# The two read-back expert results of a token are added on VectorE and GpSimd before TensorE takes them into its bank

**Trace summary.** How to read it: one execution, slowest core, us unless ns; L and a number is a source line. 1 busy time by engine, 2 the same in 40 slices (tenths; PEclk the granted TensorE clock), 3 DMA queues, 4 the chain that set the end, 5 groups by cost and what they waited for, 6 DMA issues and landing times.

```text
span 864.0 us, 10063 instructions
## 1 busy us (share of the span) xinstructions
PE 849.6 (98%) x4044; PEld 687.3 (80%) x4044; DVE 568.5 (66%) x716; ACT 427.8 (50%) x429; POOL 128.9 (15%) x126
## 2 busy tenths in 40 slices
PE   8999999999999999999999999999999999999996
PEld 6888888888888678888875988888888678888863
DVE  4542434356755889999976636425666699999947
ACT  4433232353522378888875131122214388888860
POOL 2400000011400223234220000000000223223210
PEclk9999999999999999999999999999999999999999
DMA  9983313113359399999969422220257699999953
GB/s 339 363 353 98 98 50 97 49 49 98 101 202 399 93 381 347 379 344 352 331 228 395 185 98 98 98 97 1 98 203 284 203 391 337 360 334 343 330 218 149
DMA packets 80835, 193.86 MB, mean 224 GB/s; under 512 B 8249, under 2 KB 8437, under 8 KB 80656
## 3 DMA queue, kind: packets, MB, share of 16 engines
q1 hardware_dynamic: 67344, 159.46, 51.2%
q0 software_dynamic: 13440, 33.69, 10.6%
HBM read 178.95 MB, written 30.43 MB: 242 GB/s over the span
## 4 chain that ended last, share of the span: by engine, by line
PE 92%; DVE 5%; ACT 1%; DMA 1%; issue 0%; SPq 0%; ACTq 0%
PE ps L497 62%; PE ps L884 9%; PE ps L582 3%; PE ps L827 3%; PE ps L653 2%; PE ps L556 2%; PE ps L638 2%; PE ps L855 1%; DVE xt_lo L1820 1%; DVE w_lo L1382 1%; PE ps L588 1%; PE ps L870 1%; PE ps L742 1%; PE ps L735 1%; DMA arena<-in_x_sample 1%; PE ps L514 1%
## 5 line engine op out<-in xcount | busy, mean ns | idle before, releaser
L1382 DVE TENSOR_TENSOR w_lo<-arena,w_hi 128x2048 fp32r<-128x2048 f32 x100 | 229.5, 2297 | 124.5 <-ACT w_hi L1067 123.1
L1067 ACT ACTIVATE w_hi<-arena 128x2048 fp32r<-128x2048 f32 x100 | 191.5, 1915 | 158.2 <-PE ps L497 150.6
L497 PE MATMUL ps<-w_hi,xt_hi 128*128 128x512 f32 x480 | 192.5, 401 | 0.0
L497 PE MATMUL ps<-w_hi,xt_lo 128*128 128x512 f32 x480 | 187.5, 391 | 0.0
L497 PE MATMUL ps<-w_lo,xt_hi 128*128 128x512 f32 x480 | 187.2, 390 | 0.0
L497 PE MATMUL ps<-xt_hi,w_hi 128*128 128x512 f32 (+1 forms) x336 | 125.6, 374 | 0.0
L497 PE MATMUL ps<-xt_hi,w_lo 128*128 128x512 f32 (+1 forms) x336 | 124.1, 369 | 0.0
L497 PE MATMUL ps<-xt_lo,w_hi 128*128 128x512 f32 (+1 forms) x336 | 124.0, 369 | 0.0
L497 PEld LDWEIGHTS ps<-w_hi,xt_lo 128*128 128x128 f32 x480 | 90.1, 188 | 19.2
L497 PEld LDWEIGHTS ps<-w_lo,xt_hi 128*128 128x128 f32 x480 | 90.3, 188 | 17.7
L497 PEld LDWEIGHTS ps<-w_hi,xt_hi 128*128 128x128 f32 x480 | 90.3, 188 | 17.4
(11 more groups left out here) (247 smaller groups left out, 1054.1 us busy)
## 6 DMA issues: line engine op xcount, KB each, us to landing
arena<-in_moe_w_gu SPq DMA_DIRECT2D x64, 1024.0 KB, 16.3
arena<-in_moe_w_down SPq DMA_DIRECT2D x32, 1024.0 KB, 17.2
arena<-in_mlstm_w_in SPq DMA_DIRECT2D x16, 1024.0 KB, 6.9
arena<-in_conv_w_in SPq DMA_DIRECT2D x12, 1024.0 KB, 11.5
expert_out<-ln_b POOLq DMA_DIRECT2D x8, 1024.0 KB, 13.7
arena<-expert_out SPq DMA_DIRECT2D x16, 512.0 KB, 7.6
arena<-in_mlstm_w_out SPq DMA_DIRECT2D x4, 1024.0 KB, 5.0
x_of_experts<-arena SPq DMA_DIRECT2D x8, 512.0 KB, 10.2
```

The lines of the kernel that those rows point to most:

```text
L497: ins = pe.matmul(out, a, b, start=first and n == 0, stop=last and n == 2)
L1067: act.activation(w_hi[:, parity, :], raw(slot), ACT.Copy).then_inc(s_hi, 1)
L1382: dve.tensor_tensor(w_lo[:, parity, :], raw(slot), w_hi[:, parity, :].bitcast(F32), ALU.subtract).then_inc(s_lo, 1)
```

**Timings so far.**

| what | before |
|---|---|
| timed runs, median | 870.86 us |
| the profiled execution: span | 864.0 us |
| TensorE busy | 849.6 us (98%) |
| VectorE busy | 568.5 us (66%) |
| ScalarE busy | 427.8 us (50%) |
| GpSimd busy | 128.9 us (15%) |
| chain that ended last: TensorE, all lines | 92% |
| chain that ended last: TensorE, L582 (identity matmuls of `y_back`) | 3% |

**Computes.**

```python
def _grouped_moe(x, router_w, router_b, w_gu, w_down):
    ...
    out = jnp.zeros(t.shape, F32)
    for e in range(N_EXPERTS):
        gu = t @ w_gu[e]
        h = jax.nn.silu(gu[:, :D_EXPERT]) * gu[:, D_EXPERT:]
        out = out + combine[:, e:e + 1] * (h @ w_down[e]).astype(F32)
    return out.astype(x.dtype).reshape(bsz, seq, dm)
...
        x = _layer_norm(ALPHA * x + mix, ln1_g[i], ln1_b[i])
        ffn = _grouped_moe(x, router_w, router_b, moe_w_gu[i], moe_w_down[i])
        x = _layer_norm(ALPHA * x + ffn, ln2_g[i], ln2_b[i])
```

**Change tried.** Once a tile's two results are loaded, their sum is written over the first: for tile 0 by VectorE, inside `expert_norm` (in the first layer behind the split of the first weight unit), for tiles 1 to 3 by GpSimd, at the end of its part of the experts. TensorE waits for that sum and multiplies it with the identity once per half, where it took each of the two results. Two pairs of semaphores are merged to make room for the new ones; their waits count on accordingly.

```diff
                 if t == 0:
                     nothing_in_bank(5, 0)
-                pe.wait_ge(s_yb[t], 32 * (layer + 1))
+                if t == 0:
+                    pe.wait_ge(s_yt[0], layer + 1)
+                else:
+                    pe.wait_ge(s_yt[1], (NT - 1) * layer + t)
                 for half in halves:
-                    for k in range(2):
-                        pe.matmul(ps[:, 2 * t + half, :], ident[:, :], y_back[t][:, k, half * CG:(half + 1) * CG],
-                                  start=False, stop=False)
+                    pe.matmul(ps[:, 2 * t + half, :], ident[:, :], y_back[t][:, 0, half * CG:(half + 1) * CG],
+                              start=False, stop=False)
...
                 if call == 1:
                     unit_lo(SPLIT_CONV, 0, 0)
+                dve.wait_ge(s_yb[0], 32 * (layer + 1))
+                dve.tensor_tensor(y_back[0][:, 0, :], y_back[0][:, 0, :], y_back[0][:, 1, :], ALU.add
+                                  ).then_inc(s_yt[0], 1)
                 stat(0)
                 scale_and_shift(0)
...
+                for t in range(1, NT):
+                    pool.wait_ge(s_yb[t], 32 * (layer + 1))
+                    pool.tensor_tensor(y_back[t][:, 0, :], y_back[t][:, 0, :], y_back[t][:, 1, :], ALU.add
+                                       ).then_inc(s_yt[1], 1)
```

More of the change, by code:

```diff
@@ L240, in trunk @@
         s_rowsd = sem("gate_rows_done")
-        s_colmm = sem("columns_transposed")
         s_cols = sem("columns_read")
@@ L262, in trunk @@
         s_nrow = sem("norm_rows_loaded")
-        s_nct = sem("norm_rows_transposed_then_sums_spread")
+        s_nct = sem("norm_rows_transposed_then_sums_spread_then_columns_transposed")
         s_ncol = sem("norm_columns_read")
@@ L266, in trunk @@
         s_rc = sem("router_weights_centred")
+        s_yt = [sem("first_tile_results_added"), sem("other_tiles_results_added")]
         s_gi = sem("first_gathers_issued")
@@ L282, in trunk @@
         s_za = sem("router_tile_half_read")
-        s_rlog = sem("logits_shifted")
-        s_rexp = sem("router_exps_ready")
+        s_rsoft = sem("logits_shifted_then_exps_ready")
         s_chosen = sem("experts_chosen")
@@ L707, in _ @@
                                                    ident[0:NH, 0:NH])
-                    ins.then_inc(s_colmm, 1)
+                    ins.then_inc(s_nct, 1)
                 wait = nothing
@@ L1100, in mixer_norm @@
                 act.activation(warm[:, layer, 0:1], eps_ln[:, :], ACT.Exp)
-                act.wait_ge(s_rlog, layer + 1)
-                act.activation(r_prob, r_log, ACT.Exp).then_inc(s_rexp, 1)
+                act.wait_ge(s_rsoft, 2 * layer + 1)
+                act.activation(r_prob, r_log, ACT.Exp).then_inc(s_rsoft, 1)
                 unit_hi(SPLIT0[layer] + 1, 1, raw_count(1 + 2 * layer, 1), 1)
@@ L1628, in _ @@
                     router_weights_centred()
-                    dve.wait_ge(s_colmm, 1)
+                    dve.wait_ge(s_nct, 3)
                     dve.tensor_copy(cols[:, :, :, :, :].rearrange("p a r t h -> p (a r t h)"), ps[:, 5, 0:64]
@@ L1688, in mixer_norm @@
                 dve.tensor_tensor(per_token(r_log), per_token(r_log), wide(r_one[:, :], E), ALU.subtract
-                                  ).then_inc(s_rlog, 1)
+                                  ).then_inc(s_rsoft, 1)
             def by_expert(out, of_token):
@@ L1702, in choose @@
                 in_order = group_first[:, :].unsqueeze(1).to_broadcast([P, NT * NG, GE])
-                dve.wait_ge(s_rexp, layer + 1)
+                dve.wait_ge(s_rsoft, 2 * layer + 2)
                 g = groups(r_prob)
@@ L2025, in _ @@
             pool.wait_ge(s_mb, 16)
-            pool.wait_ge(s_colmm, 1)
+            pool.wait_ge(s_nct, 3)
             pool.dma_start(spread_m.rearrange("p h r t -> p (h r t)"),
```

**Effect.** About level: a run takes 0.41% more time than it did.

The kernel became slower: 872.17 us against 868.87 us, the medians of 20 runs each, a ratio of 1.0041 with an interval of 1.0028 to 1.0055.

The account below looks back on a forecast made before the run. TensorE was taken to bound both places, with VectorE right behind. About 1.6 us from the second layer and 0.4 us from the first summed to about 2 us off 870.86, so 869.0 us, range 866.3 to 872.3 us.

Parts of the forecast that it names:

- the first layer would save 0.4 us: First layer: late add delays norm and projection, but the half sum behind is 0.86 us shorter; about 0.4 us saved.
- a wait of 4.4 us: First layer: TensorE waits 4.4 us for VectorE's add, which ends near 462.7 behind the 2.29 us weight split.
- these 2.3 us: First layer: with the shorter first tile, the norm starts about 2.3 us later, and the second normed tile as much.
- 1.15 us for the add: VectorE's add of 128x1024 takes about 1.15 us, half of L1382's 2.29 us, mostly under TensorE's filling matmuls.
- the way to 874 us: First layer's sums at half clock, GpSimd and VectorE slowing each other: some 5 us net; slower by over 0.3%: 0.18.
- 1.6 us would be saved in the second layer: Second layer: first tile's 1.72 us and perhaps 0.2 us of cadence, with 0.3 us of delay allowed; about 1.6 us saved.
- the 1.72 us of the forecast: TensorE's sums: one of two identity matmuls goes, 0.86 us a half, 1.72 us a tile; only the first tile's counts.
- the 4.29 us that the forecast read as VectorE's own pace: Second layer: VectorE's norm repeats every 4.29 us on its own, hardly under TensorE's 4.36 us a tile.
- TensorE's saving would mostly not reach the end: Little of the 6.9 us a layer off TensorE reaches the end, because VectorE stands right behind.
- 6.9 us a layer: TensorE's identity matmuls, one of two gone: 1.72 us a tile, so 6.9 us a layer come off TensorE.

Follow-up runs that it names:

- 29 filling multiplications: All of the change, but in the first layer TensorE runs 29 filling matmuls of zeros ahead of its sums, not 5; 871.66 us, ratio 1.0030 (1.0014 to 1.0045).

**Why the prediction was wrong.**

The forecast was a gain of about 2 us, from 870.86 us, the median of three runs, to 869.0 us; over 20 runs each the kernel went from 868.87 to 872.17 us, a loss of 3.3 us. The number still lies in the forecast range of 866.3 to 872.3 us, the direction is wrong.

**The main cause.** The loss is in the first layer, in the stage from the last expert's hidden transposes to the last transposes of the normed tiles, which went from 37.67 to 42.00 us, 4.33 us. VectorE's add of the first tile stood behind a weight split, and TensorE, which before ran through this stage, stood idle for 6.19 us. Two things made this gap cost time. GpSimd's add of the next tile held VectorE's add up, which took 3.36 us and not 1.23; with GpSimd's adds put after it the stage fell from 42.00 to 40.40 us, 1.60 us. And the granted clock fell to 0.50 in the gap, so that the first tile's sums ran at half speed; with TensorE kept busy by multiplications of zeros as well the stage fell further from 40.40 to 37.79 us, 2.61 us. So the two make up 4.21 of the 4.33 us. The measured times agree with the sum of the two: a ratio of 1.0041 (1.0028 to 1.0055) for the change, 1.0009 (0.9993 to 1.0026) with both taken away. The split between them rests on one trace each, since the time with GpSimd's adds moved alone, 1.0023 (1.0008 to 1.0038), overlaps with both. In the trace with GpSimd's adds moved alone and in that with both taken away the first sum begins equally late, 12.13 us behind the hidden transposes, and 2.58 of the 2.61 us lie in the first tile's sums, where the clock is the difference.

**That the first layer would save 0.4 us: wrong, it lost 4.33 us.** The forecast saw the late add, a wait of 4.4 us, and reasoned that the first tile's norm would start 2.3 us later and that shorter sums would give this back. The step that failed is these 2.3 us, by two sizes in it: 1.15 us for the add, with GpSimd's adds taken as running beside it for nothing, and the first tile's sums at full clock. Counted from the hidden transposes, the statistics of the tile's second half began 6.93 us later than before (19.44 us and not 12.51). With both surcharges taken away they began 2.56 us later, near the forecast. Of the other 4.37 us, 2.14 are the later start of the sums, and 2.23 their longer run (5.17 us and not 2.94). Without the surcharges the stage took 0.12 us more than before, so that the chain of the forecast was right to 0.5 us.

**That the danger lay in the clock and in GpSimd and VectorE slowing each other, named as the way to 874 us: this is what happened,** and in about that size: 874 us is 3.1 us above the 870.86 us that the forecast started from, and 3.3 us were measured. Not all of the first layer's sums ran at half speed, though, but the first tile's. The sum of the forecast had both at nothing, and a time slower by over 0.3% was given a chance of 0.18. For one half the trace before had a price (timeline: start us, us, engine, line, operation):

```profile
191.46 1.29 POOL L2035 TENSOR_TENSOR arena<-arena,ln_g 128x512 f32<-128x512 f32 x1 [0.28 <-ACT arena L1129]
...
191.94 2.95 DVE L1382 TENSOR_TENSOR w_lo<-arena,w_hi 128x2048 fp32r<-128x2048 f32 x1
...
194.18 1.86 POOL L2035 TENSOR_TENSOR arena<-arena,ln_g 128x512 f32<-128x512 f32 x1 [1.43 <-ACT arena L1129]
```

VectorE's weight split (L1382) began while a GpSimd product (L2035) ran and took 2.95 us, not its usual 2.29; the next product began while that split ran and took 1.86 us, not 1.29. That is the maximum of the very row whose median priced GpSimd's adds. For the clock the trace before had no price, as the granted clock falls in it nowhere ahead of the end of TensorE's work; but a gap of 4.4 us was a question to ask on an engine that the kernel feeds with filling matmuls of zeros just ahead of it.

**That 1.6 us would be saved in the second layer: right in direction, too large; 0.59 us.** The first tile's sums were 1.61 us shorter, near the 1.72 us of the forecast. But the first sum began 8.84 us after the last hidden transposes, where it began 7.93 us after them before, a delay of 0.9 us and not 0.3: the add waited for its tile to land, 7.6 us after them, and then took 1.23 us. One shift of the norm took 1.93 us and not 1.28 under GpSimd's add. The rest of the norm was 0.54 us faster, not 0.2: alone it repeats every 4.15 us, and the 4.29 us that the forecast read as VectorE's own pace had waits for TensorE in it. In the six traces with this half of the change the stretch took 28.24 to 28.63 us (29.22 before). With the change in this layer alone the kernel took 868.33 us against 869.1, a ratio of 0.9994 (0.9982 to 1.0007), which is no measurable gain.

**That TensorE's saving would mostly not reach the end: right.** TensorE's busy time fell by 7.4 us, and even with the add placed ahead of the split, the best order tried, the ratio was 0.9983 (0.9974 to 0.9992), about 1.5 us. The forecast had 6.9 us a layer off TensorE. Its busy time fell by 6.1 us at the second layer's end and by 3.9 us in the first layer's stage, where the first tile's sums ran at half speed; it rose by 2.6 us ahead of the first layer's sums, where the profiled execution had a lower clock for a while.

The Trainium skill's page "SBUF — State Buffer", section "Who interferes with whom", says that a VectorE instruction with two SBUF inputs and a GpSimd instruction that reads SBUF exclude each other for the whole instruction, and that the one that comes second stands still. The trace agrees: GpSimd's add began during the weight split and took 1.12 us over its usual 2.35, about their overlap of 1.27, while the split kept its 2.29; VectorE's add then began 2.29 us ahead of the end of GpSimd's and took 2.13 us over its 1.23. Which of two comes second isn't always seen from their starts: with the add ahead of the split, a shift of the norm that shows its start 0.01 us ahead of a GpSimd add was the one held (3.43 us and not 1.28). The same section leaves an instruction with at most one SBUF input out, unless it runs in one of VectorE's two-port modes, and the norm's scaling, which reads PSUM and SBUF, kept its 1.28 us under GpSimd's add.

Open: how often the two adds meet. It hangs on when each tile lands. In the first layer the read-back was issued between 1.17 and 3.28 us after the last hidden transposes in the traces taken, and the adds met for 2.29 us in the trace of the change and for 0.26 us in that with 29 filling multiplications. Open too: with the add ahead of the split the timed runs are 1.5 us faster than before, but in the one trace of it the two stages add up to 0.96 us more than before.

**What to carry to other kernels.**

When work leaves the bottleneck for another engine, look in that engine's own order for what the new instruction stands behind, and price the gap that this opens with the bottleneck at its lower clock, not only by its length. The adds of SBUF operands on VectorE and GpSimd didn't run side by side here: time the later one as if it began when the other ends. Look at the maximum of a row before its median is used as a price, and at what ran beside it: here the row that priced GpSimd's adds held a product of 1.86 us among those of 1.29. An exchange of two lines on VectorE, the add put ahead of the weight split, was worth more than the change itself, from a ratio of 1.0041 to 0.9983.

**What the runs showed of the hardware that was not expected.**

- GpSimd's and VectorE's instructions on SBUF operands took turns and did not share: on VectorE 3.36 us for an add of 1.23 us, and 3.43 us for a shift of the norm of 1.28 us that began 0.01 us ahead of GpSimd's add, which kept its 2.35 us.
- The granted clock fell to 0.50 in idle gaps of TensorE of 6.19 and of 4.03 us, and it rose again, at 472.1 and 471.5 us, while the first tile's sums ran at half speed. With the gap filled by multiplications of zeros it stayed at 1.00. The gap of 4.03 us cost 2.61 us in this way (40.40 and 37.79 us for the stage).
- The last scatter's landing moved by some 2 us from one execution to another, and with it the issue of the read-back (1.17 to 3.28 us after the last hidden transposes of the first layer) and the adds behind it.
